# Moving elementwise work of an encoder trunk from VectorE to GpSimd and ScalarE, and one unit's inverse norms through DRAM

## What was changed

- GpSimd makes the weight sums of the first three weights of each of the stages 0, win and 1, where VectorE made them.
- GpSimd makes the inverse-denominator products of group 1 in position blocks 2 and 3, and of group 0 in block 3 (9 products); it also makes one of the four gating products of the win quads of part 2, and the last gating product of the conv (4 pieces, channels 6 and 7).
- ScalarE seeds more tiles: 5 more in wo, 4 in wout.
- Unit 7's inverse norms go through DRAM and a broadcast read back, as those of the other units do, instead of four 512-column Ln and Exp pairs on the block-ones product.
- Two norm segments are no longer summed in pairs on VectorE before the ones-matmul.
- The places of late products, of norm multiplies and block sums at the start of a quad stage, and of the final multiplies move.

```diff
-PAIRED = {(1, 2), (1, 3), (2, 3)}
+PAIRED = {(1, 2)}
...
-    early_fins = {(7, 0): [("G", 0, 0), ("G", 1, 0)], (7, 1): [("F", 0, 0)], (7, 2): [("F", 1, 0)]}
+    early_fins = {(4, 4): [("G", 0, 0)], (5, 0): [("F", 0, 0)], (7, 0): [("G", 1, 0)], (7, 1): [("F", 1, 0)]}
...
+POOL_FINS = ((1, 2), (0, 3), (1, 3))
...
-        seeds = {"wo": lambda tt, lo, oc: tt == 3 and oc % 2 == 0, "wout": lambda tt, lo, oc: False,
+        seeds = {"wo": lambda tt, lo, oc: oc % 2 == 0 and (tt == 3 or tt == 1 and oc > 2 or tt == 2 and oc > 0), "wout": lambda tt, lo, oc: tt == 3 and oc % 2 == 0,
...
-                elif kind == "R":
-                    e.wait_ge(*at("rope", 5, 1))
-                    for j in range(4):
-                        b = ring[tok + (j,)] % 2
-                        e.wait_ge(*at("rn", 7, 0, j))
-                        e.activation(out=PS(b), in_=PS(b), func=AF.Ln, bias=eps).then_inc(*up("act_rln", "rln", 7, 0, j))
-                        e.wait_ge(*at("rln", 7, 0, j))
-                        e.activation(out=A(rbcs[7] + 512 * j, 512), in_=PS(b), func=AF.Exp, scale=-0.5).then_inc(*up("act_rex", "rex", 7, 0, j))
...
+        def z_by_pool(ch, o):
+            return ch > 5 and o in (512, 1024)
...
+        def fin_products(e, g, k, name):
+
+            d = F(dtot_of(FIN[g][-1]), 2048)[:, 512 * k:512 * k + 512]
+            e.wait_ge(*at("ginv", g, k))
+            for u in FIN[g]:
...
+                e.tensor_tensor(out=o, in0=o, in1=d[rows], op=ALU.mult).then_inc(*up(name, "fin", u, k))
...
-                        if (tt, oc) in (((1, 0), (1, 1), (3, 6)) if stage == "wo" else ((1, 0), (1, 1), (1, 2))):
-                            weight_sums_dve(e, weights[norm_of_l(gi)]["up", 0, min(oc, 2)])
...
-                    if p1 and p1.kind == "win":
-                        times_win(p1, 2)
...
             load_weight(weights[0]["up", 0, 1])
-            e.wait_ge(*at("fin", 3, 3))
+            load_weight(weights[0]["up", 0, 3])
+            for g, k in POOL_FINS:
+                fin_products(e, g, k, "pool_fin")
+            e.wait_ge(*at("fin", 3, 2))
             load_weight(weights[0]["up", 0, 2])
+            for m in (0, 1, 2):
+                weight_sums(e, weights[0]["up", 0, m], "pool")
...
+                    products_till(quads["win"][-1].n)
+                    for piece in conv_pieces(3):
+                        if z_by_pool(*piece[:2]):
+                            conv_gate(e, *piece, "pool")
...
+                if w.name == ("win", 0, win_parts[0][2]):
+                    weight_sums(e, weights["win", 0, win_parts[0][2]], "pool")
                 if w.name == (1, "up", 0, 2):
+                    for m in (0, 1, 2):
+                        weight_sums(e, weights[1]["up", 0, m], "pool")
...
-                    if (k, oc) in ((0, 5), (1, 0)):
-                        for c in CH:
-                            out_apply(k, c)
...
+                    for seg, c in out_places.get((k, oc), ()):
+                        out_apply(seg, c)
```

More of the change, by code:

```diff
@@ L439, in build @@
             elif tok[0] == "R":
-                for j in range(4 if tok[1] == 7 else 1):
-                    ring[tok + (j,)] = len(ring_key)
-                    ring_key.append(("rex", 7, 0, j) if tok[1] == 7 else ("rln",) + tok[1:])
+                ring[tok] = len(ring_key)
+                ring_key.append(("rln",) + tok[1:])
             elif tok[0] == "S":
@@ L753, in tensor @@
                     m.then_inc(*up("pe_v", "v", g, kt))
-                elif kind == "R" and u < 7:
+                elif kind == "R":
                     w = tok[2]
-                    bank_free(ring[tok + (0,)])
-                    b = ring[tok + (0,)] % 2
+                    bank_free(ring[tok])
+                    b = ring[tok] % 2
                     e.wait_ge(*at("cst",))
@@ L872, in tensor @@
                 for oc in range(8):
-                    if tt and oc == 2:
+                    if tt and oc == (3 if tt == 1 else 2):
                         norm_sum_pe(e, 1, tt - 1, emptied[norm_bank(1, tt - 1)] if tt < 3 else [("rstd", 1, tt - 3)])
@@ L983, in tensor @@
                             e.wait_ge(*at("z", c, tt))
-                        m = mm(PS(b), A(wout_at[c] + 128 * oc, 128), A(U_Z + 2048 * c + 512 * tt, 512), c == 0, c == 7)
+                        m = mm(PS(b), A(wout_at[c] + 128 * oc, 128), A(U_Z + 2048 * c + 512 * tt, 512), c == 0 and not seed, c == 7)
                     if 7 in cs:
@@ L1066, in weight_sum_1_dve @@
             if w.name[1:] == ("up", 0, 2):
-                e.wait_ge(*(at("C21", quads["win"][-1].n) if w.name[0] else at("fin", 3, 3)))
+                if w.name[0]:
+                    e.wait_ge(*at("C21", quads["win"][-1].n))
+                else:
+                    for k in (2, 3):
+                        e.wait_ge(*at("fin", 3, k))
             if w.wide:
@@ L1077, in weight_sum_1_dve, with weight_sum_2, weight_sum_4 @@
             e.tensor_tensor(out=two(w.block(S3), w.block(S1)), in0=two(w.block(A11), w.block(A21)),
-                            in1=two(w.block(A21), w.block(A22)), op=ALU.add).then_inc(*up("dve_ws", "ws1", w.name))
-        def weight_sum_2_dve(e, w):
+                            in1=two(w.block(A21), w.block(A22)), op=ALU.add).then_inc(*up(who + "_ws", "ws1", w.name))
+        def weight_sum_2(e, w, who="dve"):
             e.wait_ge(*at("ws1", w.name))
-            e.tensor_tensor(out=w.block(S2), in0=w.block(A11), in1=w.block(S1), op=ALU.add).then_inc(*up("dve_ws", "ws2", w.name))
-        def weight_sum_4_dve(e, w):
+            e.tensor_tensor(out=w.block(S2), in0=w.block(A11), in1=w.block(S1), op=ALU.add).then_inc(*up(who + "_ws", "ws2", w.name))
+        def weight_sum_4(e, w, who="dve"):
             e.wait_ge(*at("ws2", w.name))
-            e.tensor_tensor(out=w.block(S4), in0=w.block(A12), in1=w.block(S2), op=ALU.add).then_inc(*up("dve_ws", "ws4", w.name))
+            e.tensor_tensor(out=w.block(S4), in0=w.block(A12), in1=w.block(S2), op=ALU.add).then_inc(*up(who + "_ws", "ws4", w.name))
         def conv_pieces(ip):
@@ L1141, in conv_dve, with conv_gate, win_product @@
                                        op0=ALU.mult, op1=ALU.add).then_inc(*up("dve_y", "y2", ch, o))
[L1142 to L1150, removed]
+            elif not z_by_pool(ch, o):
+                conv_gate(e, ch, o, n, "dve")
+        def conv_gate(e, ch, o, n, who):
+            e.wait_ge(*at("y2", ch, o))
+            k0 = win_done(ch, 0, o // 1024)
+            for what in ("e11", "e12", "x22", "e21"):
+                e.wait_ge(*at(what, k0))
+            z = A(U_Z + 2048 * ch + o, n)
+            e.tensor_tensor(out=z, in0=z, in1=y_at[ch, o], op=ALU.mult).then_inc(*up(who + "_z", "z", ch, (o + n) // 512 - 1))
+            for tt in range(o // 512, (o + n) // 512 - 1):
+                t.also(("z", ch, tt), ("z", ch, (o + n) // 512 - 1))
+        def win_product(e, q, j, who):
+            src, name, what = [(PS(q.ba), "C11", "e11"), (PS(q.be), "C12", "e12"), (F(q.p5, 512), "e22", "x22"), (PS(q.bb), "C21", "e21")][j]
+            i, n = j // 2, j % 2 if j < 2 else 3 - j
+            v = win_dst(q, i, n)
+            e.wait_ge(*at(name, q.n))
+            e.wait_ge(*at(what, win_done(2 * q.m, 1, q.half)))
+            e.tensor_tensor(out=v, in0=v, in1=src, op=ALU.mult).then_inc(*up(who + "_w" + what, what, q.n))
         def win_free(e, q, i):
@@ L1156, in win_free @@
                 e.wait_ge(*at("z", ch - 4, 3))
+        def fin_products(e, g, k, name):
+            d = F(dtot_of(FIN[g][-1]), 2048)[:, 512 * k:512 * k + 512]
+            e.wait_ge(*at("ginv", g, k))
+            for u in FIN[g]:
+                rows = hs(0) if u == 7 else slice(0, 128)
+                o = A(oT[u] + 512 * k, 512, rows)
+                for i in range(len(parts_of(u))):
+                    for b in range(4) if u < 7 else (k,):
+                        if k in (0, 2, 3) or u == 7:
+                            e.wait_ge(*at("oev", u, i, b))
+                e.tensor_tensor(out=o, in0=o, in1=d[rows], op=ALU.mult).then_inc(*up(name, "fin", u, k))
         def out_act_pool(k, c):
@@ L1239, in scalar @@
                                      func=AF.Square).then_inc(*up("act_rsq", "rsq", u, w, half))
-                elif kind == "R" and u < 7:
-                    w, b = tok[2], ring[tok + (0,)] % 2
+                elif kind == "R":
+                    w, b = tok[2], ring[tok] % 2
                     ln = F(sq_at + 2048 * w, 512)
@@ L1315, in tiles_act @@
                             back_act(e, stage, *x[1:])
-                    if i > 1:
+                    if i > 1 and not (gi < 4 and i > len(every_tile) - 1):
                         norm_sq_act(e, gi, *every_tile[i - 2][0::4])
@@ L1380, in quads_act @@
                         e.activation(out=PS(q.bb), in_=PS(q.ba), func=AF.Copy, scale=-1.0).then_inc(*up("act_neg", "neg", q.n))
+                    if k == 0:
+                        for c in (6, 7):
```

(86 more changed lines are left out.)

44 lines of the change are left out of this document (19 added, 25 removed).

## The program it belongs to

```python
# x: (8, 2048, 1024) f32; 15 heads of 64 in 3 groups with (window, dilation) (128,1), (512,4), (2048,16)
def dilated_attention_mixer(h, w_qkv, q_norm, k_norm, w_o):
    qkv = h @ w_qkv
    ...
    q = rope(rms_norm(q, q_norm), pos)
    k = rope(rms_norm(k, k_norm), pos)
    for g in range(N_GROUPS):
        ...
        o_g, lse_g = dilated_window_group(q[:, :, sl], k[:, :, sl], v[:, :, sl], DIL_RATES[g], radius)
    wts = jax.nn.softmax(jnp.stack(lses, axis=0), axis=0)
    o = jnp.concatenate([outs[g] * wts[g][..., None] for g in range(N_GROUPS)], axis=2)
    return o.reshape(Bn, S, ATTN_WIDTH) @ w_o

def short_conv_mixer(h, w_in, conv_w, w_out):
    b, c, u = jnp.split(h @ w_in, 3, axis=-1)
    u = c * u
    up = jnp.pad(u, ((0, 0), (1, 1), (0, 0)))
    y = up[:, :-2] * conv_w[0] + up[:, 1:-1] * conv_w[1] + up[:, 2:] * conv_w[2]
    return (b * y) @ w_out

def sq_relu_mlp(h, w_up, w_down):
    a = jax.nn.relu(h @ w_up)
    return (a * a) @ w_down
...
for i in range(2):
    h = rms_norm(x, norm_mix[i])
    x = x + (dilated_attention_mixer if i == 0 else short_conv_mixer)(h, *mixer_params[i])
    x = x + sq_relu_mlp(rms_norm(x, norm_mlp[i]), *mlp_params[i])
return rms_norm(x, final_norm)
```

## The kernel as it stood

| | before |
|---|---|
| time, median of 2 runs | 1425.11 us (1422.8 to 1427.42) |
| profiled execution, its own time | 1422.27 us |
| its span, slowest core | 1420.7 us (cores: 1411.4 to 1420.7) |
| TensorE matmul busy | 1338.1 us (94%) |
| VectorE busy | 1004.3 us (71%) |
| ScalarE busy | 747.4 us (53%) |
| GpSimd busy | 85.2 us (6%) |
| mean granted TensorE clock, by core | 0.981 to 0.987 |

### Profiler output for the unedited kernel

The page is one execution under the profiler, slowest core; times in us unless marked ns, Lnnn a source line. Parts: engine busy times, 40 slices in busy tenths (PEclk is TensorE's granted clock), DMA queues, the critical chain, the costliest instruction groups (busy, mean ns, idle before and its releaser), DMA issues.

```text
span 1420.7 us, 24356 instructions; the slowest of 8 cores (1411.4 to 1420.7 us)
## 1 busy us (share of the span) xinstructions
PE 1338.1 (94%) x6722; PEld 621.6 (44%) x6722; DVE 1004.3 (71%) x1653; ACT 747.4 (53%) x1261; POOL 85.2 (6%) x143
## 2 busy tenths in 40 slices
PE   5999999788999999999999999979999999999995
PEld 2545554333344444444434444434444444444444
DVE  4666547877877677676567688779687676676666
ACT  4556667784571551643757344524651642724663
POOL 3100000300000000000000000000000000000020
PEclk9999999889999999999999999999999999999998
DMA  9842444561023222322334222242022222222216
GB/s 266 185 113 76 120 88 110 152 166 30 1 31 45 46 45 45 45 46 45 45 90 104 46 45 46 48 93 83 16 45 45 45 46 45 46 43 42 40 27 237
DMA packets 28560, 104.15 MB, mean 73 GB/s; under 512 B 3872, under 2 KB 6160, under 8 KB 25232
## 3 DMA queue, kind: packets, MB, share of 16 engines
q0 software_dynamic: 16784, 58.92, 24.1%
q1 hardware_dynamic: 11104, 43.15, 9.3%
q10 hardware_dynamic: 544, 0.52, 0.1%
HBM read 131.50 MB, written 12.70 MB: 101 GB/s over the span
## 4 chain that ended last, share of the span: by engine, by line
PE 77%; DVE 11%; issue 6%; DMA 3%; ACT 2%; DVEq 1%; SPq 0%; ACTq 0%; POOLq 0%
PE psum L686 75%; DVE arena L1419 3%; DVE arena L357 2%; DMA arena<-xT 2%; PE psum L308 2%; DVE arena L1033 1%; DVE arena L1800 1%; DVE arena L1136 1%; DVE arena L1140 1%; DMA arena<-arena 1%; DMA arena<-wdn 1%; ACT arena L1167 0%; DVE psum L1419 0%; DMA arena<-xs 0%; DVE arena L1148 0%
## 5 line engine op out<-in xcount | busy, mean ns | idle before, releaser
L686 PE MATMUL psum<-arena 128*128 128x512 bf16 (+6 forms) x6558 | 1305.6, 365 | 54.5 <-DVE arena L1419 13.8
L686 PEld LDWEIGHTS psum<-arena 128*128 128x128 bf16 (+2 forms) x6558 | 605.4, 101 | 750.9 <-issue 140.6
L1419 DVE TENSOR_TENSOR arena<-arena 128x512 bf16<-128x512 bf16 (+4 forms) x506 | 306.6, 628 | 51.1 <-ACT arena L1266 18.7
L1419 DVE TENSOR_TENSOR arena<-arena,psum 128x512 f32<-128x512 f32 (+1 forms) x272 | 190.0, 714 | 51.5 <-PE psum L686 48.1
L1419 DVE TENSOR_TENSOR psum<-arena,psum 128x512 f32<-128x512 f32 x144 | 100.2, 696 | 158.2 <-PE psum L686 158.2
L1380 ACT ACTIVATE psum<-psum 128x512 f32<-128x512 f32 x144 | 83.8, 582 | 225.5 <-DVE arena L1419 183.5
L1339 ACT ACTIVATE arena<-psum 128x512 bf16<-128x512 f32 x192 | 114.1, 594 | 73.5 <-PE psum L686 73.3
L1394 ACT COPY arena<-psum 128x512 f32<-128x512 f32 x144 | 84.4, 586 | 106.9 <-PE psum L686 106.1
L316 ACT ACTIVATE arena<-arena 128x512 bf16<-128x512 f32 (+1 forms) x148 | 82.5, 591 | 86.8 <-DVE arena L1033 71.8
L1167 ACT CAST arena<-psum 128x512 bf16<-128x512 f32 (+2 forms) x124 | 81.3, 671 | 53.6 <-PE psum L686 46.6
L357 DVE SCALAR_TENSOR_TENSOR arena<-arena 128x512 bf16<-128x512 f32 (+1 forms) x136 | 92.4, 739 | 20.2 <-ACT arena L352 20.2
(11 more groups left out here) (53 smaller groups left out, 413.6 us busy)
## 6 DMA issues: line engine op xcount, KB each, us to landing
arena<-wup POOLq DMA_DIRECT2D x32, 512.0 KB, 6.2
arena<-wdn POOLq DMA_DIRECT2D x32, 512.0 KB, 6.0
arena<-xT SPq DMA_DIRECT2D x8, 1024.0 KB, 23.5
arena<-arena SPq DMA_DIRECT2D x30, 256.0 KB, 4.2
arena<-scr SPq DMA_DIRECT2D x28, 256.0 KB, 4.2
arena<-xT POOLq DMA_DIRECT2D x6, 1024.0 KB, 10.3
arena<-win POOLq DMA_DIRECT2D x12, 512.0 KB, 5.1
outT<-arena SPq DMA_DIRECT2D x12, 512.0 KB, 4.2
```

The costliest lines, as they stand in the source:

```text
L686: return e.matmul(out, lhsT=l, rhs=r, start=first, stop=last, skip_group_check=True)
L1419: e.tensor_tensor(out=out, in0=in0, in1=in1, op=op).then_inc(*up(*key))
```

## On the chip

The edit hardly moved the run time (-0.44%).

The changed kernel takes 1417.61 us (median of 11 runs) against 1423.11 us (median of 10). Their ratio is 0.9956, 95% interval 0.9946 to 0.9966: 5 to 8 us faster. The profiled execution took 1419.16 us, its span on the slowest core is 1417.5 us. (Some runs of a program on all 8 cores are disturbed and slower; every ratio here leaves them out, and in experiment 5, where they were three of six, the ratio is to be read and not the median of 1474.68 us.)

The account below looks back on a forecast made before the run. The prediction took TensorE to bound the kernel, busy 1338 of 1421 us, with at most 83 us to win. Its terms, 5 + 2 + 5 + 1.5 - 1.8 = 12 us, gave 1413 us, range 1402 to 1425.

Parts of the forecast that it names:

- TensorE bounds the kernel, and only its idle time can be won: Whole kernel: TensorE is busy 1338 of 1421 us, so at most 83 us can be won; eight added ones-matmuls cost 1.8 us.
- 5 us from lifting 13 us of work off VectorE in wo and the entry to stage 0: From 300 to 400 us: 13 us of work leaves VectorE, returning about half of TensorE's 9 us idle, 5 us.
- GpSimd needs about twice VectorE's time, but starts tens of microseconds ahead of use: Moved operations: 1340 against 690 ns, an estimated 5 us for one weight's three sums, started tens of microseconds before use.
- 5 us back from 900 to 1000 us: There eight products, four conv gates, three weight sums and four adds leave VectorE, busy 85 of 100 us: 5 us back.
- 2 us from ScalarE with unit 7's norms through DRAM: From 180 to 300 us: ScalarE loses eight 512-column Ln and Exp operations, gets two; worth about 2 us with the clock.
- 1 to 2 us from the unpaired segments and the spread-out final multiplies: Unpaired norm segments and final multiplies spread out together give 1 to 2 us, entered as 1.5 in the sum.
- The strongest way to the other side, GpSimd slowing VectorE: At each stage entry TensorE waits, as GpSimd's work slows VectorE's operations or delays queued weight loads; time ends at 1432 us.

Follow-up runs that it names:

- experiment 5: The kernel before with the spread-out final multiplies and added seeded tiles (5 in wo, 4 in wout), no new GpSimd arithmetic: ratio 0.9923 to the kernel before.

## Review

### Why the time fell by 6 us and not by 12

The main cause of the measured gain is the order of the last stage. Spreading the final norm's multiplies over the last tiles, alone, took the kernel before from 1424.34 to 1418.18 us (ratio 0.996); taking it out of the changed kernel gave 1425.62 us (ratio 1.0013). Before, VectorE made them in blocks of five and eight, 3.3 to 5.4 us each, and the next residual adds and squares stood behind a block; the last residual add ended at 1412.5 us, after a block of eight. After, it ended at 1408.0 us, and the sixteen multiplies that no tile waits for came behind it. TensorE's wait in front of the last ones-matmuls fell from 6.1 to 1.3 us.

The traces also say where the rest went. The table has the mean of the eight cores in each profiled execution, in us. The marks are the first residual add of wo and ScalarE's 144 copies with the sign turned (line 1380 before, 1399 after), one for each quad: 60 in stage 0, 24 in win, 60 in stage 1. Up to wo, kernels with the same code differ by about 1 us.

| stretch | before | multiplies spread alone | and the added seeds | whole change | whole change, GpSimd's new arithmetic cut to 8 columns |
|---|---|---|---|---|---|
| start to wo's first add | 301.4 | 302.5 | 302.7 | 302.3 | 302.5 |
| wo, to the first quad of stage 0 | 68.9 | 68.7 | 63.7 | 62.6 | 58.8 |
| stage 0, to the first quad of win | 402.3 | 403.6 | 402.2 | 404.0 | 403.0 |
| the first 11 quads of win | 67.3 | 67.3 | 67.3 | 70.7 | 66.9 |
| the rest of win's quads | 76.5 | 76.5 | 76.7 | 77.1 | 74.7 |
| conv and wout, to the first quad of stage 1 | 80.7 | 80.7 | 80.8 | 79.6 | 75.5 |
| stage 1, to its last quad | 359.9 | 360.1 | 360.0 | 361.5 | 361.6 |
| from there to the end | 58.9 | 52.5 | 53.4 | 52.6 | 52.7 |

The change wins 6.3 us in wo and as much at the end, and the rows between give back about what wo won. It loses 3.4 us in the first quads of win, where GpSimd's arithmetic is the reason: with that cut the loss is gone. It loses 1.2 us in the first four quads of stage 0 (24.4, then 25.6 us) and 1.5 us in stage 1, and there nothing is won back with the arithmetic cut (25.6 and 361.6 us). The norm multiplies and block sums that the change moved stand at the start of these stages, but no run moved them back alone.

The forecast was 1413 us, from 12 us of gain; measured were 6.3 us ((1 - 0.9956) x 1423.1) and 1417.6 us. The time lies in the range, and the direction was right. The gain is half of the forecast one, and the time looks closer than that because the forecast started from 1425.1 us, the median of two runs, where ten runs gave 1423.1: from there 12 us of gain would be 1411 us. Step by step:

- **TensorE bounds the kernel, and only its idle time can be won.** This held: its busy time stayed (1338.1, then 1341.2 us), and the gains are waits that got shorter. The ones-matmuls, eight more of them, took 1.4 us more (38.7, then 40.1 us); 1.8 were forecast.
- **5 us from lifting 13 us of work off VectorE in wo and the entry to stage 0.** The gain came, and by another path. From wo's first add to the fifth quad of stage 0 it took 93.3 us before and 88.2 after, 5 us less; but the multiplies and seeds alone, with no new work on GpSimd, give 88.1. The step took VectorE's relief as the sum of the durations removed. VectorE was busy 57.9 us in wo before, 54.8 with the seeds, 45.1 with GpSimd's share taken off and its arithmetic cut, and 56.7 in the changed kernel: what GpSimd took over is worth about 9.7 us, and 11.6 us were lost again, since VectorE's other instructions grew. Two norm multiplies of 1.41 us became 3.33 us while GpSimd made its sums.
- **GpSimd needs about twice VectorE's time, but starts tens of microseconds ahead of use.** This set an f32 operation of 128x512 on GpSimd (1340 ns) against a bf16 one of 128x1024 on VectorE (685 ns). For the bf16 sums that moved, at equal shapes, GpSimd took 3.4 times as long (2290 against 683 ns) and 3.1 times (1328 against 422 ns). The estimate of 5 us for one weight's three sums held (2.29 + 1.33 + 1.35 us). Ahead of use they were in wo, where they ended at 346 us and the first quad's sign-turning copy came at 370; in win they were not: the first two weights' sums ran from 767 to 778 us and that copy came at 773. The sum has no term for this place, and it cost 3.4 us.
- **5 us back from 900 to 1000 us.** This step failed. TensorE's busy time there went from 88.25 to 88.82 us, at a lower granted clock (0.95, not 1.00), and the stretch from win's last quad to stage 1's first became 1.1 us shorter, not 5. Of the eight products that were to leave VectorE there, six stand between 797 and 891 us. GpSimd, which issues in order, waited for the conv's last gates before it issued three weight loads at 947 us; they met the 4 MB of residual on its way back from DRAM, asked for at 952 to 953 us in both kernels: its first part took 12.4 us to land instead of 6.6, and the wait for it grew from 5.0 to 10.9 us. Undoing that alone cost more: with the gates back on VectorE the loads went out at 927.5 us, GpSimd's sums fell on the conv's multiply-adds (one grew from 0.75 to 2.43 us), the residual was asked for 8.6 us later, and the time was 1422.3 us.
- **2 us from ScalarE with unit 7's norms through DRAM.** Not seen: TensorE was busy 104.04 us from 180 to 300 us before and 103.27 us after, while ScalarE was busy 5.7 us less. TensorE's waits that end with ScalarE did shrink there, from 7.5 to 4.2 us, but those that end with VectorE grew from 6.8 to 12.1 us; the longest after, 6.6 us, ended with a copy on VectorE. The first residual add of wo came no earlier (301.4 us before, 302.3 after). This part wasn't run alone.
- **1 to 2 us from the unpaired segments and the spread-out final multiplies.** The way it works was right, the term too small by a factor of three or more: the multiplies alone gave 5.7 us. The profile before showed the price, 6.1 us of waits in front of the last ones-matmuls, and the forecast did not read it. What the unpaired segments gave was not run alone.
- **The strongest way to the other side, GpSimd slowing VectorE.** It was given 1432 us as a whole outcome; it came true as a part. With the multiplies spread out and ScalarE's added seeds alone, the kernel takes 1413 us (ratio 0.9923), so the rest of the change, GpSimd's work with it, costs about 4.7 us (0.9956 - 0.9923, of 1423). With GpSimd's new arithmetic cut to 8 columns, TensorE reading unsummed blocks for the missing sums and everything else kept, the time was 1406.2 us (ratio 0.9872) and VectorE busy 971.3 instead of 1001.8 us. So the rest of the change would win about 7 us (0.9923 - 0.9872) if that arithmetic cost nothing, and the arithmetic costs up to 12 us (0.9956 - 0.9872).

In the Trainium skill, the page "SBUF — State Buffer" says under "Who interferes with whom" that a VectorE instruction with two inputs in SBUF, the memory that holds the activations and weights here, contends with a GpSimd instruction that reads SBUF. The traces agree: such instructions took 3.33 us for two instead of 1.41, and residual adds with one operand in PSUM kept 0.68 us beside the same sums. The same section says that the order of issue decides who blocks; the durations from 329 to 346 us fit engines that take turns: both grew, and GpSimd's 512-column sum took 1.42 us there against 1.15 us from 956 us on, where VectorE waited for a DMA.

So the time landed in the range partly by luck, as errors cancelled: the order of the last stage was sized at a third of its worth or less, and the exchange of VectorE's work for GpSimd's was booked as a gain where it was none. By stage the 4.7 us lie mostly in the first quads of win (3.4 us) and in the stages 0 and 1. Not settled is how they divide between the win sums, the win products, the inverse-denominator products, the moved norm multiplies, the unpaired segments and the DRAM trip. Only the first sums of stages 0 and 1 were moved back to VectorE alone; the time stayed even (ratio 0.9963 against 0.9956), but wo became 3.3 us shorter, and the first four quads of stage 0 and the stretch with conv and wout 1.5 and 2.6 us longer.

### What to carry to other kernels

Work moved to GpSimd is not subtracted from VectorE: in each stretch count VectorE's instructions that read two operands from SBUF and price them at up to three times their length while GpSimd reads too (a multiply-add grew from 0.75 to 2.43 us); place GpSimd's arithmetic where VectorE waits or reads PSUM. ScalarE's seeding of PSUM took adds off VectorE at no such price: the norm's multiply stayed at 770 ns, and it gave 5 us, all of it in wo, where TensorE had waited for VectorE. And in the last stage put work that nothing waits for behind the adds and squares that the last norm waits for; it was a small edit, and alone it was worth about as much as the whole change.

### What the runs showed of the hardware

- A VectorE multiply-add of 128x512 took 0.75 us alone and 2.43 us beside a GpSimd sum. GpSimd's 128x1024 sum took 2.1 us alone and up to 2.66 us beside VectorE.
- Cutting GpSimd's new arithmetic to 8 columns took 56.9 us off its busy time (158.0, then 101.2) and freed 30.5 us of VectorE (1001.8, then 971.3), with the same number of instructions on both.
- In the changed kernel GpSimd took 2290 ns on average for a 128x1024 bf16 sum and 1328 ns for a 128x512 one, VectorE 683 and 422 ns.
- With three weight loads of 512 KB issued 5 us ahead of it, the first part of a 4 MB read from DRAM took 12.4 us to land; with the loads issued 33 us ahead it took 6.7 us.
